# Input loading, first weight unit, norm scales and key choice rearranged in a fused transformer kernel

## The diff under test

The input is loaded by column halves. After the left halves comes the left half of weight unit 0, after the right halves its right half, each with its own semaphore; the SyncE loop leaves unit 0 out. TensorE makes ten products of the identity ahead of its first transposes, and the transposes of the right columns wait for the right halves only. Unit 0 makes the products of `w_hi` with `h_hi` and `h_lo` for a half before those of `w_lo`. The scaled diagonals are written by ScalarE (`scale_on_diagonal`) in place of VectorE, for all norms but that of number 5, and `norm_late` loads ScalarE's Sqrt table after the high parts instead of before them. The eight rounds of `choose(1, ...)` stand as 4 ahead of the units, then 2, 1, 1, in place of 2, 2, 2, 2, and the mask is made at unit 2 instead of 3. `cumulated(0)`, `segments(0)` and `decay(0)` are one unit later or later in their unit; `sc_gate` is waited for after the up products; the second half of `branch_a(3)` comes after `branch_b(0)`.

```diff
-            for t in range(NT):
-                sp.dma_start(X[:, t, :], x[t * P:(t + 1) * P, :]).then_inc(ev("x_loaded"), 16)
+            for half, side in ((0, "left"), (1, "right")):
+                cols = slice(half * HALF, (half + 1) * HALF)
+                for t in range(NT):
+                    sp.dma_start(X[:, t, cols], x[t * P:(t + 1) * P, cols]).then_inc(ev(f"x_{side}_loaded"), 16)
+                sp.dma_start(ring[:, 0, cols], stream[0][:, cols]) \
+                    .then_inc(loaded[0] if half else ev("first_half_in"), 16)
...
                     pe.wait_ge(ev("ident_made"), 1)
-                    pe.wait_ge(ev("x_loaded"), 16 * NT)
+                    for _ in range(10):
+                        mm(psum[0][:, 0:P], ident[:], ident[:], start=True, stop=True)
+                    pe.wait_ge(ev("x_left_loaded"), 16 * NT)
                 for j in range(4):
+                    if n == 0 and j == 2:
+                        pe.wait_ge(ev("x_right_loaded"), 16 * NT)
...
+                def first_unit():
+                    dst = bank("idx0")[:, 0:S]
+                    for half in range(2):
+                        pe.wait_ge(*half_rounded("l0_index", 0, 0, half))
+                        for c in range(4):
+                            k = 4 * half + c
+                            if k % 2 == 0:
+                                pe.wait_ge(*read_out(f"hT0_{k // 2}"))
+                            high, _ = weights("l0_index", 0, half, slice(c * P, (c + 1) * P))
+                            for v in (h_hi, h_lo):
+                                mm(dst, high, v[:, k, :], start=k == 0 and v is h_hi, stop=False, skip_group_check=True)
+                        pe.wait_ge(*half_split("l0_index", 0, 0, half))
+                        for c in range(4):
+                            k = 4 * half + c
+                            _, low = weights("l0_index", 0, half, slice(c * P, (c + 1) * P))
+                            last = mm(dst, low, h_hi[:, k, :], start=False, stop=k == KC - 1, skip_group_check=True)
+                        last.then_inc(halves_used, 1)
...
-                    if u == 8:
+                    if u == 9:
                         cumulated(0)
-                    if u == 9:
                         inputs_turned(0)
                         inputs_turned(2)
...
                     pe.wait_ge(*before_turn(f"sc_up{q}", turn))
-                    pe.wait_ge(*before_turn(f"sc_gate{q}", turn))
                     for h in range(2):
                         feature(bank(f"sc_up{q}")[:, h * S:(h + 1) * S], phase, e + h, i,
                                 2 if phase == "sc_head" and h == 0 else None)
+                    pe.wait_ge(*before_turn(f"sc_gate{q}", turn))
...
-                branch_a(3)
+                branch_a(3, (0,))
                 pe.wait_ge(*read_out("ybT"))
                 branch_b(0)
+                branch_a(3, (1,))
...
+            def scale_on_diagonal(n):
+                act.wait_ge(ev("inverse_rms"), NTH[n] + 1)
+                for t in range(NT):
+                    ins = A(diag[:, t * P:(t + 1) * P], ident[:], ACT.Copy, scale=stat[:, 6 + t:7 + t])
+                ins.then_inc(ev("diag"), 1)
...
             def norm_late(n, gain, name=None):
+                high(n, gain)
                 A(warm[:], epst[:], ACT.Sqrt)
-                high(n, gain)
...
                 follow("l0_index", 0)
                 root(0)
-                for e in range(1, 4):
+                follow("l0_index", 1)
+                scale_on_diagonal(0)
+                for e in (2, 3):
                     follow("l0_index", e)
...
                 for u in range(12):
-                    if u == 10:
+                    follow("l0_feature", 4 + u)
+                    if u == 11:
                         decay(0)
-                    follow("l0_feature", 4 + u)
...
+                        if phase == f"{name}_head" and k == 0:
+                            scale_on_diagonal(n)
...
+                    if phase == "sc_head":
+                        scale_on_diagonal(2)
...
+                        if i == q == 0:
+                            scale_on_diagonal(6)
...
-                chain(V.reciprocal(stat[:, 6:8], stat[:, 4:6]))
-                for t in range(NT):
-                    ins = V.tensor_scalar(diag[:, t * P:(t + 1) * P], ident[:], stat[:, 6 + t:7 + t], None, ALU.mult)
-                ins.then_inc(ev("diag"), 1)
+                V.reciprocal(stat[:, 6:8], stat[:, 4:6]).then_inc(ev("inverse_rms"), 1)
...
                 scores(1)
+                choose(1, TOPK // 16)
...
-                    if u == 3:
-                        choose(1, TOPK // 32)
-                        chosen_mask(1)
                     if u in STEP_AFTER:
                         attend(STEP_AFTER[u])
...
                     if u < 3:
-                        choose(1, TOPK // 32)
+                        choose(1, (2, 1, 1)[u])
+                    if u == 2:
+                        chosen_mask(1)
...
-                    if u == 9:
-                        segments(0)
                     if u == 10:
...
                         dve.wait_ge(*read_out("cb"))
+                        segments(0)
                         inputs(0)
                         inputs(2)
```

More of the change, by code:

```diff
@@ L551, in _ @@
                     for e in range(p.units):
+                        if p.first + e == 0:
+                            continue
                         if p.first + e >= SLOTS:
@@ L788, in mixer0 @@
             def mixer0():
-                for e in range(6):
-                    feature(bank(f"idx{e // 2}")[:, (e % 2) * S:(e % 2 + 1) * S], "l0_index", e, 0,
-                            0 if e == 0 else None)
+                def first_unit():
[15 more added lines that the diff above has]
+                        last.then_inc(halves_used, 1)
+                first_unit()
+                for e in range(1, 6):
+                    feature(bank(f"idx{e // 2}")[:, (e % 2) * S:(e % 2 + 1) * S], "l0_index", e)
                     if e == 2:
@@ L1232, in mixer2, with branch_a @@
                 ya = YA.rearrange("p (h t) -> p h t", h=HG_H)
-                def branch_a(j):
-                    pe.wait_ge(*before_turn(f"bra{j}"))
-                    for n in range(2):
+                def branch_a(j, halves=range(2)):
+                    if 0 in halves:
+                        pe.wait_ge(*before_turn(f"bra{j}"))
+                    for n in halves:
                         for k in range(4):
@@ L1241, in branch_a @@
                                       start=(k == 0), stop=(k == 3))
-                    last.then_inc(*fills(f"bra{j}"))
+                    if 1 in halves:
+                        last.then_inc(*fills(f"bra{j}"))
                 def branch_b(j):
@@ L1364, in round_unit @@
             def round_unit(phase, e, i=0, halves=range(2)):
-                act.wait_ge(*unit_in(phase, e, i))
+                if (phase, e, halves) == ("l0_index", 0, (0,)):
+                    act.wait_ge(ev("first_half_in"), 16)
+                else:
+                    act.wait_ge(*unit_in(phase, e, i))
                 for k in halves:
@@ L1890, in _ @@
             round_unit("l0_index", 1)
-            act.wait_ge(ev("x_loaded"), 16 * NT)
+            act.wait_ge(ev("x_left_loaded"), 16 * NT)
+            act.wait_ge(ev("x_right_loaded"), 16 * NT)
             for t in range(NT):
```

## The computation

```python
def _rmsnorm(x, w):
    xf = x.astype(jnp.float32)
    y = xf * lax.rsqrt(jnp.mean(xf * xf, axis=-1, keepdims=True) + EPS)
    return y.astype(x.dtype) * w

def _parallel_mixer_layer(x, attn_norm, in_w, kv_norm, w_uk, w_uv, conv_w, conv_b,
                          dt_bias, A_log, D, ssm_norm, out_w):
    h = _rmsnorm(x, attn_norm) @ in_w
    q, ckv, iq, ik, iw, z, xbc, dt = _split(h, A_SIZES + B_SIZES)
    y_a = _dsa_attention(q, _rmsnorm(ckv, kv_norm), iq, ik, iw, w_uk, w_uv)   # attends to chosen keys only
    y_b = _mamba2(z, xbc, dt, conv_w, conv_b, dt_bias, A_log, D, ssm_norm)
    return x + jnp.concatenate([y_a, y_b], axis=-1) @ out_w

# first_block: mixer layer, SwiGLU FFN, short convolution layer, SwiGLU FFN, final norm
# second_block: x + merged branches (gated recurrence, dilated attention), then x + peer_ffn
def reference(x, ...):
    x = first_block(x, ...)
    return second_block(x, ...)
```

## The kernel as it stood

| what | before |
|---|---|
| time, median of three runs | 1720.01 us |
| profiled execution: its time, its span | 1724.72 us, 1723.0 us |
| granted TensorE clock, mean | 0.996 |
| TensorE matmul busy | 1691.7 us (98%) |
| GpSimd busy | 1051.0 us (61%) |
| VectorE busy | 1021.8 us (59%) |
| ScalarE busy | 997.8 us (58%) |
| chain that ended last: TensorE, GpSimd, issue | 77%, 11%, 5% |
| bytes read from HBM | 290.69 MB |

### One profiled run, no edit

The page is one execution under the profiler, slowest core; times in us unless marked ns, Lnnn a source line. Parts: engine busy times, 40 slices in busy tenths (PEclk is TensorE's granted clock), DMA queues, the critical chain, the costliest instruction groups (busy, mean ns, idle before and its releaser), DMA issues.

```text
span 1723.0 us, 30505 instructions
## 1 busy us (share of the span) xinstructions
PE 1691.7 (98%) x9862; PEld 1479.3 (86%) x9862; DVE 1021.8 (59%) x2260; ACT 997.8 (58%) x1959; POOL 1051.0 (61%) x828
## 2 busy tenths in 40 slices
PE   8999999999999999999999999999999999999999
PEld 8888788888988887999988888888999888888887
DVE  3784433234343334674533888867999866666776
ACT  5655655555465556665535667666666555555554
POOL 8446799997989998985637899987666400000000
PEclk9999999999999999999999999999999999999999
DMA  6233455554545554543514455554455555556774
GB/s 230 94 111 122 147 192 185 187 190 153 186 162 191 186 187 166 196 148 123 196 62 147 162 181 194 183 183 162 159 163 167 180 195 194 191 189 220 243 244 168
DMA packets 91853, 299.01 MB, mean 174 GB/s; under 512 B 10208, under 2 KB 22624, under 8 KB 91520
## 3 DMA queue, kind: packets, MB, share of 16 engines
q1 hardware_dynamic: 91152, 293.64, 51.2%
q0 software_dynamic: 480, 4.35, 0.7%
q10 hardware_dynamic: 144, 0.08, 0.0%
HBM read 290.69 MB, written 7.34 MB: 173 GB/s over the span
## 4 chain that ended last, share of the span: by engine, by line
PE 77%; POOL 11%; issue 5%; DVE 3%; ACT 2%; DMA 0%; POOLq 0%; SPq 0%; DVEq 0%; ACTq 0%
PE bank L692 45%; PE bank L724 15%; POOL w_lo L636 11%; PE bank L725 7%; PE bank L1325 3%; PE bank L1240 1%; PE bank L670 1%; ACT w_hi L1371 1%; PE bank L770 1%; PE bank L784 0%; DMA ring<-stream 0%; DVE arena L2131 0%; PE bank L913 0%; PE bank L1250 0%; ACT h_high_and_low L1387 0%
## 5 line engine op out<-in xcount | busy, mean ns | idle before, releaser
L636 POOL TENSOR_TENSOR w_lo<-ring,w_hi 128x512 fp32r<-128x512 f32 x804 | 1043.5, 1307 | 310.8 <-ACT w_hi L1371 270.5
L1371 ACT ACTIVATE w_hi<-ring 128x512 fp32r<-128x512 f32 x1060 | 666.6, 632 | 634.8 <-PE bank L692 369.3
L724 PE MATMUL bank<-h_high_and_low,w_hi 128*128 128x512 f32 x1728 | 617.3, 400 | 0.5 <-POOL w_lo L636 0.5
L725 PE MATMUL bank<-h_high_and_low,w_lo 128*128 128x256 f32 x1728 | 484.6, 280 | 0.0
L724 PEld LDWEIGHTS bank<-h_high_and_low,w_hi 128*128 128x128 f32 x1728 | 324.8, 188 | 78.2 <-POOL w_lo L636 0.8
L725 PEld LDWEIGHTS bank<-h_high_and_low,w_lo 128*128 128x128 f32 x1728 | 326.4, 189 | 1.6
L692 PE MATMUL bank<-h_high_and_low,w_hi 128*128 128x256 f32 x1504 | 287.3, 289 | 7.6 <-DVE h_high_and_low L1917 3.1
L692 PE MATMUL bank<-w_hi,A_hi 128*128 128x512 f32 x728 | 284.4, 391 | 1.3 <-DVE A_lo L2668 0.7
L692 PE MATMUL bank<-w_lo,A_hi 128*128 128x512 f32 x728 | 283.8, 390 | 0.0
L692 PE MATMUL bank<-w_hi,A_lo 128*128 128x512 f32 x728 | 283.2, 389 | 0.0
L692 PEld LDWEIGHTS bank<-h_high_and_low,w_hi 128*128 128x128 f32 x1504 | 242.1, 195 | 11.3 <-issue 4.0
(11 more groups left out here) (365 smaller groups left out, 1692.4 us busy)
## 6 DMA issues: line engine op xcount, KB each, us to landing
ring<-stream SPq DMA_DIRECT2D x530, 512.0 KB, 3.3
spill<-mask_parts SPq DMA_DIRECT2D x48, 128.0 KB, 1.7
XN<-spill SPq DMA_DIRECT2D x48, 128.0 KB, 3.4
arena<-branch_w POOLq DMA_DIRECT2D x1, 3072.0 KB, 12.8
X<-x SPq DMA_DIRECT2D x2, 512.0 KB, 4.1
arena<-kv_w SPq DMA_DIRECT2D x1, 1024.0 KB, 8.0
out<-X SPq DMA_DIRECT2D x4, 256.0 KB, 2.1
arena<-row POOLq DMA_DIRECT2D x1, 512.0 KB, 5.0
```

The source lines that it names most:

```text
L636: nc.gpsimd.tensor_tensor(w_lo[:, hs, :], ring[:, slot(phase, e), k * HALF:(k + 1) * HALF], w_hi[:, hs, :].bitcast(F32), ALU.subtract) \
L724: mm(dst[:, 0:2 * S], high, h[:, k, :, :], start=k == 0, stop=False, skip_group_check=True)
L725: last = mm(dst[:, 0:S], low, h_hi[:, k, :], start=False, stop=k == KC - 1, skip_group_check=True)
L1371: A(w_hi[:, half_slot(phase, e, k), :], ring[:, slot(phase, e), k * HALF:(k + 1) * HALF], ACT.Copy).then_inc(rounded, 1)
```

## On the chip

Run time stayed within half a per cent, down by 0.24%.

| what | before | after |
|---|---|---|
| time, median of nine runs each | 1719.26 us (1717.98 to 1722.67) | 1715.11 us (1714.28 to 1716.46) |
| ratio, 95% interval | | 0.9976 (0.9966 to 0.9985) |
| profiled execution: its time, its span | 1724.72 us, 1723.0 us | 1716.13 us, 1714.4 us |

A forecast was written before the change was run, and what follows sets the result against it. The prediction took the kernel as bound by TensorE, busy 98% of the span. Key choice 5 us, front 3 us and norms 2.5 us sum to 10.5 us, less 1 us: 1710.5 us, range 1704.5 to 1717.

The forecast's parts named there:

- key choice: Second token tile: four rounds moved into VectorE's pause ahead of 63.85 us; waits give 2.0 us, clock about 3.1, 5 in all.
- the norms: At the norms: VectorE's diagonals cost 1.9 us of waits, low parts 3.1 us; about 2.5 us to be won.
- the wait for the attended rows at 97.10 us: TensorE's wait of 1.88 us there stays and may grow; 1 us taken off the sum.
- The front: Kernel start: first product, at 10.88 us before, some 2 us earlier, and about 1 us of speed: 3 us.
- The fear that ScalarE's diagonals hold up the rounding: Weight rounding delayed, plus new half-clock pauses at two places: gains returned, 6 us added, 1726 us; chance of slower 0.05.

## Afterwards

### Why the prediction fell short

The main cause of the measured outcome: the 5 us expected of the earlier key choice never came, as TensorE's wait only moved, and a part of the diff that was not priced lost 3.15 us. What is gained comes from the norms above all, where ScalarE makes the diagonals and loads its Sqrt table after the high parts. With the norms alone put back, the changed kernel took 0.9997 (0.9987 to 1.0006) of the time before, in place of 0.9976 (on another chip), and its stages grew by 4.3 us. The stages are pieces of one profiled execution of each kernel, cut at the same instructions of TensorE.

- **The key choice, forecast at 5 us, gave nothing: this is the step that failed.** The prediction took the pauses of 1.52 and 0.45 us near 82 us, and the half-clock stretch behind them, as TensorE's own loss, and set aside 1 us for the wait for the attended rows at 97.10 us. The pauses did go. But VectorE's queue from attention step 3 to the attended rows took 13.6 us after and 13.7 us before, so TensorE waited 4.84 us at its end in place of 1.88 us, and the clock fell to 0.50 there instead. The stretch from the index products to the transposes behind the ninth weight unit took 56.70 us in place of 55.90 us. With the choice alone moved the kernel before took 0.9990 of its time, and the stretch 56.92 us; with the attended rows alone moved ahead of three convolutions and an attention step it took 53.71 us, with both moves 51.04 us. The interval of the run with the choice alone (0.9981 to 1.0000) excludes the 0.9971 that a gain of 5 us would be.
- **The deferral of `cumulated(0)`, `segments(0)` and `decay(0)` was not priced: 3.15 us lost.** ScalarE loaded its table for the exponentials (1.28 us) only at 121.67 us, VectorE waited 3.40 us for them, and TensorE then 1.65 and 0.86 us. With these three alone put back, the stage behind the stretch took 23.32 us again in place of 26.47 us.
- **The front, forecast at 3 us, gave about 1 us.** The first product came at 10.14 us in place of 10.88 us, and the first eight took 1.20 us, which is full clock. But the right halves of the input, queued behind the left halves and half a weight unit, held the transposes until 9.29 us, and the high products of the second half waited another 0.54 us for VectorE at 12.35 us. The front was not run alone; its number is from the stages of four kernels with it (50.15 to 50.35 us, mean 50.25 us) and four without (50.58 to 51.80 us, mean 51.28 us). The lowest of the latter owes its lead to an earlier rise of the clock: its products took 0.40 us a pair from 11.29 us on, where the kernel before, with the same start, needed 0.63 us until about 14 us. The Trainium skill, page "TensorE: Matmul & The Clock Gate", section "What's actually happening", says that the number of products at the low clock at the start of a kernel varies from run to run; these two starts agree.
- **The norms, forecast at 2.5 us, gave 4.3 us.** The mechanism was right and the size low. A VectorE diagonal took 1.1 us beside GpSimd's work, and 0.27 us where it ran alone (at 924.90 us before); ScalarE's takes 0.39 us, with TensorE waiting for none. The Trainium skill, page "SBUF — State Buffer", section "SBUF: two separate sides", says that VectorE and GpSimd share one pair of ports as an exclusive lock, and that ScalarE never waits for it; the trace agrees with 1.1 us against 0.27 and 0.39 us. How the 4.3 us divide between the diagonals and the later table load was not measured. The diagonals by VectorE before and by ScalarE after (count; shortest, median and longest in ns; first and last start):

```profile
L1956 DVE TENSOR_SCALAR XN<-ident,stat x10: 274/1134/1398, 16.6 to 924.9; 128x128 f32<-128x128 f32 x10
```

```profile
L1422 ACT ACTIVATE XN<-ident,stat x10: 385/388/402, 17.7 to 919.6; 128x128 f32<-128x128 f32 x10
```

- **Two small parts of the diff were not priced and helped.** Waiting for the `sc_gate` bank behind the up products gave 2.05 us (97.84 to 95.79 us with the norms put back). The split of `branch_a(3)` took away a wait of 1.27 us at 888.81 us, and its stage went down by 1.1 us. Neither was undone alone; the numbers are read from the stages. For the split they hold in every profile: the same hundred products around that wait take 20.2 us in the four kernels without it and 18.7 us in the four with it.
- **The fear that ScalarE's diagonals hold up the rounding did not come true:** no wait of TensorE names them.

The parts by the stages: front 1.0, norms 4.3, `sc_gate` 2.05 and branch 1.1 us gained make 8.45 us; less 0.8 us for the stretch and 3.15 us for the deferral leaves 4.5 us, beside 4.15 us by the medians. Against the forecast, some 10 us fell short (the choice, the deferral, the front), and 5 us that were not forecast (the two small parts, and 1.8 us at the norms) made up for half of it. That the total came as near as it did is in part luck.

### What to carry to other kernels

Where an engine waits twice in a row for one other engine, sum the other's queue between the two waits before adding their prices: if it has no idle time there, taking away the first wait moves it to the second. Here 13.6 us of VectorE's unbroken work were the limit, and the cheap repair was to put the short operation that TensorE needs (0.9 us of attended rows) ahead of the long ones, which brought the stretch from 56.70 to 51.03 us. Price each small reordering in a diff by what stands behind it in order, with the table load that it moves: one such cost 3.15 us, as much as had been hoped of the whole front.

### What the runs showed of the hardware

- A pause of 4.84 us of TensorE was followed by 5.3 to 6.8 us at a granted clock of 0.50 (1.2 GHz) in all four kernels that had it. Shorter pauses did it in some executions and not in others. The five profiles with a wait of 1.48 us at norm 6 have the same instructions around it; behind it the clock fell in two, the kernel before among them, and not in three, and that stage took 29.8 us or 28.5 us. After a pause of 1.88 us at 97.10 us in the kernel before the clock did not fall; after one of 1.81 us at 102.84 us, in the kernel with both moves, it did.
- The clock also fell with no pause at all. TensorE was busy all the time in the kernel before when its granted clock went to 0.50 at about 786 us, and products of a pair took 0.63 us in place of 0.40 us. It had come from 2.7 us of 24 products of two columns each, and some 1.3 us of weight products behind them. Seven of the eight profiles show such a fall, during the last of these 24 or within 1.5 us behind them; the kernel with the key choice alone moved, with the same 24 products, kept its full clock, and its stage was 1.2 to 1.5 us shorter than in the other kernels without the branch's split. That the two-column products are the cause is not shown. The kernel before:

```profile
781.63 2.74 PE L1128 MATMUL bank<-tri_and_block,arena 128*128 128x2 f32 x24
```

- In the stage from the expert scores on, the same products run at two speeds at a granted clock of 1.00. By the groups of instructions of that stage the 512-column products took 399 ns in the kernel before and in the changed one with the attended rows early, and 394 ns in the changed kernel and in the one before with the attended rows early; it makes 3.2 to 3.9 us over the stage, and goes with no edit:

```profile
L724 PE MATMUL bank<-h_high_and_low,w_hi 128*128 128x512 f32 x608 | 215.1, 399 | 0.0
```

```profile
L734 PE MATMUL bank<-h_high_and_low,w_hi 128*128 128x512 f32 x608 | 211.3, 394 | 0.4 <-POOL w_lo L642 0.4
```

The first is the kernel before, the second the changed one. What sets it stays open.
